# Experts stage: the down weights' loads move from SyncE's DMA queue to ScalarE's

## The chip, the cores and the metric

The program runs on one core of a Trainium2 chip. The metric is the device time of one execution in microseconds (us). Most executions of one kernel agree within 0.3%. Engines are named as in the profile: PE is TensorE, with PEld its weight loads, DVE is VectorE, ACT is ScalarE, POOL is GpSimd and SP is SyncE. SP, ACT and POOL can each issue DMA transfers, and each has a queue of its own.

## The reference, cut to what matters

One decoder layer is computed for 1056 tokens (1024 of a prompt, 32 of eight sampled sequences). It has a mixing part (a recurrent branch and windowed attention) and a mixture of 16 experts, all in fp32 with 1024 model columns. Only the experts are touched here. Each token goes to two experts. The reference computes every expert densely; the kernel computes the chosen ones only:

```
hg  = u @ w_gate[e]                  # 1024 -> 512
hu  = u @ w_up[e]                    # 1024 -> 512
act = silu(hg) * hu * weight(token, e)
out = out + act @ w_down[e]          # 512 -> 1024
```

Each of the three weight matrices of an expert has 2 MiB (512 x 1024 fp32), so 6 MiB per expert and 96 MiB for the stage.

## The kernel before

**Stages.** `program` (line 136) runs `front`, `attention`, `sampling` and `mixing` one after the other, then `experts` (line 2339) and `finish` (line 2713). The experts stage runs from about 744 us to 1291 us of the span.

**Tiles.** The (token, expert) pairs are sorted by expert into tiles of 128 rows. A tile has rows of one expert only. With this input there are 27 tiles, 0 to 26, and each expert has one, two, three or five of them, in order. Which expert a tile has is only known on the chip (`route["expert"]`), so every engine loops over tiles and asks, with `when_new` (line 2416), whether tile t has another expert than tile t - 1. If so, a block is run that makes the new expert's weights ready.

**Precision.** A product of fp32 matrices is made as three matmuls (`product`, line 2644): each operand is split in a high part, rounded by ACT (`copy` to fp32r), and a low part, the rest, subtracted by DVE. So the weights of each expert pass through these steps:

- a DMA into one raw buffer per matrix (`e_wg`, `e_wu`, `e_wd` in the profile);
- ACT's `split` and `split_down` (lines 2466 and 2474) cast the raw buffer into the high part (`e_gateh`, `e_uph`, `e_downh`), four casts a matrix;
- DVE's `rest` and `rest_down` (lines 2574 and 2581) subtract the high part from the raw buffer into the low part (`e_gatel`, `e_upl`, `e_downl`), four subtractions a matrix, each behind the cast of the same piece.

There is a single raw buffer for each matrix. It is free for the next expert's load when DVE's last subtraction of it is done (semaphores `s_wl` for gate and up, `s_dl` for down).

**A step.** The engines run in steps, one for each tile t (`pair` does two). Their order within a step is written out by hand:

- PE (line 2688): gate of tile t + 1, the transpose of tile t's hidden rows (`turn_hidden`), up of tile t + 1, first half of the transpose of tile t + 2's input (`turn`), first half of down of tile t, second half of `turn`, second half of down.
- ACT (line 2503): `hidden` (the high part `e_hTh` of tile t's transposed hidden rows), `gate_tanh` of tile t + 1, the two `y_half` of tile t - 1 (a copy out of PSUM, then the DMA of it to `scratch_y`), first `x_half` of tile t + 2, the gate split if tile t + 2 has a new expert, second `x_half`, the up split under the same condition, and last `split_down` if tile t + 1 has a new expert.
- DVE (line 2607): `hidden_rest` (the low part `e_hTl`), `gated` and `hidden` of tile t + 1, then for each `x_half` and each split of ACT its rest, with `rest_down` last.

PE's down of tile t waits for `e_hTl` of tile t (semaphore `s_hc`) and, for a new expert, for the rests of down (`s_dl`).

**The loads.** SP's program (line 2424) issues all of the weight loads. Its order is again written out: for e = 2 to 15, gate of expert e (waits for half of `s_wl` of expert e - 1), up of expert e (waits for the other half), then down of expert e - 1 (waits for `s_dl` of expert e - 2); after the loop, down of expert 15. Then SP waits for the number of pairs and stores zeros to the tiles that no token fills (line 2459). ACT's own queue carries the stores of y only (line 2501), POOL's the gathers of the tokens' rows (line 2555).

**Terms used below.** Three kinds of step are told apart. In a *double step* ACT and DVE split gate and up of one expert and down of the expert before it. There are eight: ACT's down casts start at 815.9, 872.3, 889.5, 909.3, 927.7, 946.3, 1208.1 and 1225.3 us. In a *down-only step* they split down alone: seven, at 834.4, 965.3, 1003.0, 1094.9, 1132.6, 1170.5 and 1240.6 us. The other steps have a gate and up split alone, or none.

Of the kernel before, what the change touches and what calls it, by code (L numbers as in the profile page):

```python
# [30 lines left out]
P = 128  # L31
# [20 lines left out]
NE = 16  # L52
NG = 4
FE = 512
KF = FE // P
# [17 lines left out]
def ds(a, n):  # L73
    return bass.ds(a, n)
# [2264 lines left out]
def experts(nc, a, out, dram, ident, logits, route, ew, s_rows, tables, s_tables):  # L2339
# [12 lines left out]
    with ExitStack() as ctx:  # L2352
# [5 lines left out]
        s_gu_w, s_d_w = {n: ew[f"s_{n}"] for n in ("gate", "up")}, ew["s_d"]  # L2358
# [27 lines left out]
        s_dl = S("e_dl")  # L2386
# [19 lines left out]
        def each_pair(eng, fn, start=0):  # L2406

            with eng.Fori(start, FULL) as i:
                fn(2 * i)
            n = eng.value_load(route["pairs"][0:1, 0:1], min_val=FULL, max_val=PAIRED)  # L2410
            with eng.Fori(FULL, PAIRED) as i:
                with eng.If(i < n):
                    fn(2 * i)
            return 2 * n

        def when_new(eng, t, fn, *more):

            e = eng.value_load(route["expert"][0:1, ds(t, 1)], min_val=0, max_val=NE - 1)
            before = eng.value_load(route["expert"][0:1, ds(t - 1, 1)], min_val=0, max_val=NE - 1)
            with eng.If(before < e):  # L2420
                fn(e, t, *more)

        @block.sync
        def _(sp):
            def load_gate_up(e):
                for name, split in (("gate", GUC // 2), ("up", GUC)):
                    sp.wait_ge(s_wl.sem, s_wl.at(GUC * (e - 1) + split))
                    sp.dma_start(ew[name][:, :, :], a[f"w_exp_{name}"][ds(e, 1), :, :].rearrange("o (k p) f -> p (o k) f", p=P)).then_inc(s_gu_w[name].sem, s_gu_w[name].unit)

            def load_down(e):  # L2430
                if not isinstance(e, int) or e >= 1:
                    sp.wait_ge(s_dl.sem, s_dl.at(KF * e))
                sp.dma_start(ew["down"][:, :, :], a["w_exp_down"][ds(e, 1), :, :].rearrange("o (k p) f -> p (o k) f", p=P)).then_inc(s_d_w.sem, s_d_w.unit)


            load_routes(sp)
            for rows in s_rows["x1"], s_rows["u2"]:
                sp.wait_ge(rows[0].sem, rows[0].at(NT // 2 + 1))
                sp.wait_ge(rows[1].sem, rows[1].at(NT // 2))
            load_down(0)  # L2440
            sp.wait_ge(s_x[1].sem, s_x[1].at(1))
            load_gate_up(1)
            gt, lng, lnb = tables
            sp.dma_start(gt[:, :], dram["mod"][0:1, (NMOD - 1) * D:NMOD * D].to_broadcast([P, D])).then_inc(s_tables.sem, s_tables.unit)
            sp.dma_start(lng[:, :], a["ln2_g"].rearrange("(o n) -> o n", o=1).to_broadcast([P, D])).then_inc(s_tables.sem, s_tables.unit)
            sp.dma_start(lnb[:, :], a["ln2_b"].rearrange("(o n) -> o n", o=1).to_broadcast([P, D])).then_inc(s_tables.sem, s_tables.unit)
            with sp.Fori(2, NE) as e:
                load_gate_up(e)
                load_down(e - 1)
            load_down(NE - 1)  # L2450

            sp.wait_ge(s_ready.sem, s_ready.at(1))
            n = sp.value_load(route["pairs"][0:1, 0:1], min_val=FULL, max_val=PAIRED)
            sp.wait_ge(s_zero.sem, s_zero.at(1))
            with sp.Fori(FULL + 1, PAIRED + 1) as i:
                with sp.If(i > n):
                    for par in range(2):
                        for half in range(2):
                            sp.dma_start(dram["y"][ds((2 * i - 1 + par) * P, P), half * 512:(half + 1) * 512], zero[:, :]).then_inc(s_un.sem, s_un.unit)
                with sp.If(i <= n):  # L2460
                    sp.sem_inc(s_un.sem, 4 * s_un.unit)
            sp.wait_ge(s_un.sem, s_un.at(4 * (PAIRED - FULL)))

        @block.scalar
        def _(act):
            def split(e, t, name):
                done = s_ga if name == "gate" else s_up
                act.wait_ge(s_gu_w[name].sem, s_gu_w[name].at(e + 1))
                act.wait_ge(done.sem, done.at(t))
                act.sem_inc(s_pass, 1)  # L2470
                for k in range(0, KD, 2):
                    nc.scalar.copy(w[name][H_][:, k:k + 2, :], ew[name][:, k:k + 2, :]).then_inc(s_wh.sem, s_wh.unit)  # L2472

            def split_down(e, t):
                act.wait_ge(s_d_w.sem, s_d_w.at(e + 1))
                act.wait_ge(s_dn.sem, s_dn.at(2 * t))
                act.sem_inc(s_pass, 1)
                for k in range(KF):
                    nc.scalar.copy(w["down"][H_][:, k, :], ew["down"][:, k, :]).then_inc(s_dh.sem, s_dh.unit)  # L2479

            def x_half(t, par, half):
                act.wait_ge(s_t.sem, s_t.at(2 * t + half + 1))
                act.wait_ge(s_up.sem, s_up.at(t - 1))
                nc.scalar.copy(xT[H_][:, par, 4 * half:4 * half + 4, :], psT[:, :, :]).then_inc(s_xh.sem, s_xh.unit)  # L2484

            def gate_tanh(t, par):
                act.wait_ge(s_ga.sem, s_ga.at(t + 1))
                act.wait_ge(s_h1.sem, s_h1.at(t))
                nc.scalar.activation(th[:, :], psG[:, par, 0, :], ACT.Tanh, scale=0.5).then_inc(s_th.sem, s_th.unit)

            def hidden(t, par):
                act.wait_ge(s_ht.sem, s_ht.at(t + 1))
                act.wait_ge(s_dn.sem, s_dn.at(2 * (t - 1)))
                nc.scalar.copy(hT[H_][:, par, :, :], psH[:, :, :]).then_inc(s_hh.sem, s_hh.unit)

            def y_half(t, half):
                act.wait_ge(s_dn.sem, s_dn.at(2 * t + half + 1))
                act.wait_ge(s_o[half].sem, s_o[half].at(t))
                nc.scalar.copy(y[:, half, :], psY[:, half, :]).then_inc(s_y.sem, s_y.unit)
                act.wait_ge(s_y.sem, s_y.at(2 * t + half + 1))  # L2500
                act.dma_start(dram["y"][ds(t * P, P), half * 512:(half + 1) * 512], y[:, half, :]).then_inc(s_o[half].sem, s_o[half].unit)

            def pair(t0):
                for par in range(2):
                    t = t0 + par
                    hidden(t, par)
                    gate_tanh(t + 1, 1 - par)
                    if not isinstance(t, int) or t >= 1:
                        y_half(t - 1, 0)
                        y_half(t - 1, 1)  # L2510
                    x_half(t + 2, par, 0)
                    when_new(act, t + 2, split, "gate")
                    x_half(t + 2, par, 1)
                    when_new(act, t + 2, split, "up")
                    when_new(act, t + 1, split_down)

            exponentials(act)
            split(0, 0, "gate")
            split(0, 0, "up")
            x_half(0, 0, 0)  # L2520
            x_half(0, 0, 1)
            x_half(1, 1, 0)
            x_half(1, 1, 1)
            split_down(0, 0)
            act.wait_ge(s_ready.sem, s_ready.at(1))
            gate_tanh(0, 0)
            when_new(act, 1, split, "gate")
            when_new(act, 1, split, "up")
            pair(0)
            t = each_pair(act, pair, 1)  # L2530
            hidden(t, 0)
            y_half(t - 1, 0)
            y_half(t - 1, 1)
            y_half(t, 0)
            y_half(t, 1)
            for p in range(2):
                act.wait_ge(s_o[p].sem, s_o[p].at(t + 1))
            act.sem_inc(s_pass, 1)

        @block.gpsimd  # L2540
# [413 lines left out]
```

## Time and profile before

| | |
|---|---|
| median of 3 runs | 1365.11 us (1361.82 to 1368.63) |
| the profiled execution, its own time | 1364.86 us |
| its span, first to last instruction | 1363.0 us |
| mean granted TensorE clock | 0.931 of full speed |
| PE busy over the span | 1191.4 us, 87% |
| DVE busy | 745.4 us, 55% |
| ACT busy | 577.3 us, 42% |
| 16 loads of each of the three weight matrices | 2048 KB each |

The profile is of one execution. A row of the list of instructions in order of time has the start in us from the span's start, the duration in us, engine, line, operation, output<-input and shapes, and in brackets how long the engine had been idle before it and what released it. Successive instructions of one kind are merged in one row ("x4"), with the duration of them all. A queue's row ("SPq", "ACTq") is an instruction of the engine's sequencer, such as the issue of a DMA. Matmuls overlap: one of 512 columns lasts some 0.40 us in the records while the next begins 0.23 us after it.

### The profile page before, as it was taken

To read this page: it belongs to the slowest core of one execution; us is meant where nothing else is said; L and a number is where in the kernel's file an instruction comes from. 1 tells how busy PE (TensorE), PEld (TensorE's weight loads), DVE (VectorE), ACT (ScalarE), POOL (GpSimd) and SP (SyncE) were. 2 spreads that over 40 slices of the span, in tenths; PEclk is the share of its full clock that TensorE was granted. 3 is DMA by queue.
4 is the path that set the end of the run, shared out by engine and by line. 5 is a ranking of instruction groups with operands and counts; after the bars stand their busy time and mean duration, and the time that the engine had idled before them with its cause. 6 is when DMAs were issued, how large, how long until landed. Compare 5 with 4: busy or idle time off the path is not lost. (4 is left out here: it accounts for less than half of the span.)

```text
span 1363.0 us, 20902 instructions
## 1 busy us (share of the span) xinstructions
PE 1191.4 (87%) x6933; PEld 904.2 (66%) x6934; DVE 745.4 (55%) x1247; ACT 577.3 (42%) x845; POOL 139.6 (10%) x129
## 2 busy tenths in 40 slices
PE   5699899999799979879993499999999999999672
PEld 3699777876355658437872377777778877778530
DVE  3357534433456747536645686799521455574157
ACT  2556442111355644322333165678521455573133
POOL 0000000000000000002331200101000000010064
PEclk8799899999799989969996699999999999999886
DMA  9995931259669948975325585999541555595193
GB/s 332 356 313 207 347 118 57 78 200 309 253 213 360 313 129 282 304 213 180 137 100 186 184 332 213 389 380 399 209 186 62 212 199 204 209 377 200 58 383 118
DMA packets 102028, 316.94 MB, mean 233 GB/s; under 512 B 12845, under 2 KB 21533, under 8 KB 95290
## 3 DMA queue, kind: packets, MB, share of 16 engines
q1 hardware_dynamic: 85146, 273.97, 57.6%
q0 software_dynamic: 6432, 23.33, 4.7%
q10 hardware_dynamic: 10384, 18.76, 3.7%
q8 instruction: 41, 0.67, 0.2%
q14 instruction: 25, 0.20, 0.1%
HBM read 281.22 MB, written 101.93 MB: 281 GB/s over the span
## 5 line engine op out<-in xcount | busy, mean ns | idle before, releaser
L2584 DVE TENSOR_TENSOR e_downl<-e_wd,e_downh 128x1024 fp32r<-128x1024 f32 x64 | 74.1, 1220 | 63.4 <-ACT e_downh L2479 63.4
L2646 PE MATMUL e_psY<-e_downh,e_hTh 128*128 128x512 f32 x216 | 91.2, 422 | 13.7 <-DVE e_hTl L2605 12.3
L2479 ACT CAST e_downh<-e_wd 128x1024 fp32r<-128x1024 f32 x64 | 62.4, 1048 | 68.3 <-DMA e_wd<-in_w_exp_down 68.3
L552 PE MATMUL n_psA<-n_wh,u_h 128*128 128x512 f32 (+1 forms) x216 | 88.1, 408 | 0.4 <-DVE n_wl L811 0.4
L2646 PE MATMUL e_psG<-e_gateh,e_xTh 128*128 128x512 f32 x216 | 86.5, 400 | 2.0 <-DVE e_gatel L2578 2.0
L2646 PE MATMUL e_psG<-e_uph,e_xTh 128*128 128x512 f32 x216 | 87.8, 406 | 0.2 <-issue 0.2
L2647 PE MATMUL e_psY<-e_downh,e_hTl 128*128 128x512 f32 x216 | 86.1, 399 | 0.0
L2648 PE MATMUL e_psY<-e_downl,e_hTh 128*128 128x512 f32 x216 | 86.0, 398 | 0.0
L554 PE MATMUL n_psA<-n_wh,u_l 128*128 128x512 f32 (+1 forms) x216 | 86.0, 398 | 0.0
L2647 PE MATMUL e_psG<-e_gateh,e_xTl 128*128 128x512 f32 x216 | 85.9, 398 | 0.0
L2648 PE MATMUL e_psG<-e_gatel,e_xTh 128*128 128x512 f32 x216 | 85.9, 398 | 0.0
L553 PE MATMUL n_psA<-n_wl,u_h 128*128 128x512 f32 (+1 forms) x216 | 85.4, 395 | 0.0
L2647 PE MATMUL e_psG<-e_uph,e_xTl 128*128 128x512 f32 x216 | 85.3, 395 | 0.0
L2648 PE MATMUL e_psG<-e_upl,e_xTh 128*128 128x512 f32 x216 | 85.2, 395 | 0.0
L2578 DVE TENSOR_TENSOR e_gatel<-e_wg,e_gateh 128x1024 fp32r<-128x1024 f32 x64 | 74.1, 1220 | 17.1 <-ACT e_gateh L2472 17.1
L2484 ACT CAST e_xTh<-e_psT 128x512 fp32r<-128x512 f32 x56 | 32.7, 584 | 107.7 <-PE e_psT L2641 99.8
L2578 DVE TENSOR_TENSOR e_upl<-e_wu,e_uph 128x1024 fp32r<-128x1024 f32 x64 | 73.9, 1217 | 0.0
L2472 ACT CAST e_gateh<-e_wg 128x1024 fp32r<-128x1024 f32 x64 | 62.4, 1047 | 13.2 <-issue 12.7
L2589 DVE TENSOR_TENSOR e_xTl<-e_psT,e_xTh 128x512 fp32r<-128x512 f32 x56 | 38.6, 689 | 46.9 <-ACT e_xTh L2484 46.9
L2472 ACT CAST e_uph<-e_wu 128x1024 fp32r<-128x1024 f32 x64 | 62.4, 1050 | 3.2 <-DMA e_wu<-in_w_exp_up 3.2
L2646 PEld LDWEIGHTS e_psY<-e_downh,e_hTh 128*128 128x128 f32 x216 | 41.3, 191 | 24.6 <-DVE e_downl L2584 11.0
L2552 POOL COPY e_ids<-ids 128x1 int32 (+1 forms) x28 | 15.1, 541 | 413.5 <-PE e_psT L2641 409.1
(406 smaller groups left out, 2608.3 us busy)
## 6 DMA issues: line engine op xcount, KB each, us to landing
e_wg<-in_w_exp_gate SPq DMA_DIRECT2D x16, 2048.0 KB
e_wu<-in_w_exp_up SPq DMA_DIRECT2D x16, 2048.0 KB
e_wd<-in_w_exp_down SPq DMA_DIRECT2D x16, 2048.0 KB, 14.2
out_k_s<-in_cache_win_k SPq DMA_DIRECT2D x8, 4088.0 KB, 21.9
out_v_s<-in_cache_win_v SPq DMA_DIRECT2D x8, 4088.0 KB, 34.7
a_wring<-in_w_ada SPq DMA_DIRECT2D x16, 1024.0 KB, 5.5
scratch_y<-e_y ACTq DMA_DIRECT2D x54, 256.0 KB, 4.1
n_wr<-in_w_in SPq DMA_DIRECT2D x20, 512.0 KB, 7.8
```

Source lines behind the costliest of these rows:

```text
L552: nc.tensor.matmul(dst, lh, rh, start=(k == 0), stop=False)
L553: nc.tensor.matmul(dst, lh, rl, start=False, stop=False)
L554: last = nc.tensor.matmul(dst, ll, rh, start=False, stop=(k == KD - 1))
L2472: nc.scalar.copy(w[name][H_][:, k:k + 2, :], ew[name][:, k:k + 2, :]).then_inc(s_wh.sem, s_wh.unit)
L2479: nc.scalar.copy(w["down"][H_][:, k, :], ew["down"][:, k, :]).then_inc(s_dh.sem, s_dh.unit)
L2484: nc.scalar.copy(xT[H_][:, par, 4 * half:4 * half + 4, :], psT[:, :, :]).then_inc(s_xh.sem, s_xh.unit)
L2578: nc.vector.tensor_tensor(w[name][L_][:, 2 * i:2 * i + 2, :], ew[name][:, 2 * i:2 * i + 2, :], w[name][H_][:, 2 * i:2 * i + 2, :], ALU.sub ...
L2584: nc.vector.tensor_tensor(w["down"][L_][:, k, :], ew["down"][:, k, :], w["down"][H_][:, k, :], ALU.subtract).then_inc(s_dl.sem, s_dl.unit)
L2589: nc.vector.tensor_tensor(xT[L_][:, par, blocks, :], psT[:, :, :], xT[H_][:, par, blocks, :], ALU.subtract).then_inc(s_tc.sem, s_tc.unit)
L2646: nc.tensor.matmul(dst, left[H_], right[H_], start=first, stop=False)
L2647: nc.tensor.matmul(dst, left[L_], right[H_], start=False, stop=False)
L2648: return nc.tensor.matmul(dst, left[H_], right[L_], start=False, stop=last)
```

## The change

`load_down` goes from SP's program. SP issues the down load of expert 0 and no other; gate and up stay as they were. ACT's `split_down` gets three lines behind its four casts: a wait until DVE has done all of the four subtractions of this expert's down weights, a computed number `following` (e + 1, and for e = 15, 15 again), and the load of that expert's down weights on ACT's queue. So one load more is issued than before, a second one of expert 15. At its end ACT waits for that too.

```diff
-            def load_down(e):
-                if not isinstance(e, int) or e >= 1:
-                    sp.wait_ge(s_dl.sem, s_dl.at(KF * e))
-                sp.dma_start(ew["down"][:, :, :], a["w_exp_down"][ds(e, 1), :, :].rearrange("o (k p) f -> p (o k) f", p=P)).then_inc(s_d_w.sem, s_d_w.unit)
-
...
-            load_down(0)
+            sp.dma_start(ew["down"][:, :, :], a["w_exp_down"][0, :, :].rearrange("(k p) f -> p k f", p=P)).then_inc(s_d_w.sem, s_d_w.unit)
             sp.wait_ge(s_x[1].sem, s_x[1].at(1))
             load_gate_up(1)
...
             with sp.Fori(2, NE) as e:
                 load_gate_up(e)
-                load_down(e - 1)
-            load_down(NE - 1)
...
                 for k in range(KF):
                     nc.scalar.copy(w["down"][H_][:, k, :], ew["down"][:, k, :]).then_inc(s_dh.sem, s_dh.unit)
+                act.wait_ge(s_dl.sem, s_dl.at(KF * (e + 1)))
+                following = nc.s_assert_within(e + 1 - (e + 1) // NE, 0, NE - 1, skip_runtime_bounds_check_because="e is below NE")
+                act.dma_start(ew["down"][:, :, :], a["w_exp_down"][ds(following, 1), :, :].rearrange("o (k p) f -> p (o k) f", p=P)).then_inc(s_d_w.sem, s_d_w.unit)
...
             for p in range(2):
                 act.wait_ge(s_o[p].sem, s_o[p].at(t + 1))
+            act.wait_ge(s_d_w.sem, s_d_w.at(NE + 1))
             act.sem_inc(s_pass, 1)
```

## Rows read from the trace of the kernel before

**Rows 1.** The page's costliest groups: busy us, mean ns, idle before and its releaser.
```profile
L2479 ACT CAST e_downh<-e_wd 128x1024 fp32r<-128x1024 f32 x64 | 62.4, 1048 | 68.3 <-DMA e_wd<-in_w_exp_down 68.3
```

**Rows 2.** Waits of PE from 960 to 1180 us: us in total, times, longest.
```profile
PE e_psY L2646 <- DVE e_hTl L2605: 5.8, 5, 1.4
```

**Rows 3.** Busy time by stretch: PE, PEld, DVE, ACT, POOL, granted clock, DMA share, GB/s.
```profile
878.00:953.00 75.00, 73.58 (x337) 59.06 (x338) 68.68 (x71) 59.48 (x73) 8.58 (x8) 1.00 1.03 392
1010.00:1082.00 72.00, 72.00 (x337) 58.49 (x336) 22.73 (x29) 20.91 (x32) 5.05 (x8) 1.00 0.28 92
```

**Rows 4.** PE in order of time: first down matmul of tiles 4, 8, 10, 11, 12.
```profile
878.86 0.50 PE L2646 MATMUL e_psY<-e_downh,e_hTh 128*128 128x512 f32 x1 [1.24 <-DVE e_hTl L2605]
...
952.81 0.49 PE L2646 MATMUL e_psY<-e_downh,e_hTh 128*128 128x512 f32 x1
...
989.91 0.48 PE L2646 MATMUL e_psY<-e_downh,e_hTh 128*128 128x512 f32 x1
...
1009.53 0.50 PE L2646 MATMUL e_psY<-e_downh,e_hTh 128*128 128x512 f32 x1 [1.28 <-DVE e_hTl L2605]
...
1027.64 0.48 PE L2646 MATMUL e_psY<-e_downh,e_hTh 128*128 128x512 f32 x1
```

**Rows 5.** All down loads (e_wd): from issue to landing.
```profile
DMA to landing us min/median/max: 8.1/14.2/18.1
```

**Rows 6.** ACT in order of time: a down-only step, and the next step's hidden cast.
```profile
993.43 0.59 ACT L2484 CAST e_xTh<-e_psT 128x512 fp32r<-128x512 f32 x1 [2.64 <-PE e_psT L2641]
1002.98 3.90 ACT L2479 CAST e_downh<-e_wd 128x1024 fp32r<-128x1024 f32 x4 [8.97 <-DMA e_wd<-in_w_exp_down]
...
1021.99 0.59 ACT L2494 CAST e_hTh<-e_psH 128x512 fp32r<-128x512 f32 x1 [8.34 <-PE e_psH L2674]
```

**Rows 7.** ACT's sequencer by line: duration ns min/median/max, first and last start.
```profile
L2418 ACTq TENSOR_LOAD <-expert_i x80: 272/280/757, 783.4 to 1274.1; - x80
L2419 ACTq TENSOR_LOAD <-expert_i x80: 271/278/533, 784.2 to 1274.6; - x80
L2501 ACTq DMA_DIRECT2D scratch_y<-e_y x54: 338/343/372, 821.3 to 1288.7; - x54
L2501 ACTq FUSED_REGOPS  x52: 37/47/56, 839.8 to 1288.6; - x52
```

**Rows 8.** ACT in order of time, a double step's end and the next one's start.
```profile
909.31 3.90 ACT L2479 CAST e_downh<-e_wd 128x1024 fp32r<-128x1024 f32 x4 [1.91 <-DMA e_wd<-in_w_exp_down]
913.11 0.58 ACT L2494 CAST e_hTh<-e_psH 128x512 fp32r<-128x512 f32 x1
...
916.69 0.59 ACT L2484 CAST e_xTh<-e_psT 128x512 fp32r<-128x512 f32 x1 [0.68 <-ACT e_y L2499]
918.19 3.90 ACT L2472 CAST e_gateh<-e_wg 128x1024 fp32r<-128x1024 f32 x4 [0.91 <-issue]
```

**Rows 9.** DVE in order of time, the same steps.
```profile
914.95 0.68 DVE L2605 TENSOR_TENSOR e_hTl<-e_psH,e_hTh 128x512 fp32r<-128x512 f32 x1
...
919.27 4.64 DVE L2578 TENSOR_TENSOR e_gatel<-e_wg,e_gateh 128x1024 fp32r<-128x1024 f32 x4 [1.27 <-ACT e_gateh L2472]
...
933.50 0.69 DVE L2605 TENSOR_TENSOR e_hTl<-e_psH,e_hTh 128x512 fp32r<-128x512 f32 x1
```

**Rows 10.** SP in order of time: two issues of the down load.
```profile
915.19 0.37 SPq L2433 DMA_DIRECT2D e_wd<-in_w_exp_down  x1
...
1077.09 1.17 SPq L2433 DMA_DIRECT2D e_wd<-in_w_exp_down  x1
```

**Rows 11.** DVE in order of time: the down rest of the second double step.
```profile
873.40 4.63 DVE L2584 TENSOR_TENSOR e_downl<-e_wd,e_downh 128x1024 fp32r<-128x1024 f32 x4 [1.57 <-ACT e_downh L2479]
```

**Rows 12.** DVE, ACT and PE at the start of the stage.
```profile
784.68 4.63 DVE L2584 TENSOR_TENSOR e_downl<-e_wd,e_downh 128x1024 fp32r<-128x1024 f32 x4 [0.26 <-ACT e_downh L2479]
...
787.87 3.89 ACT L2472 CAST e_gateh<-e_wg 128x1024 fp32r<-128x1024 f32 x4
...
791.09 0.50 PE L2646 MATMUL e_psG<-e_gateh,e_xTh 128*128 128x512 f32 x1 [2.02 <-DVE e_gatel L2578]
```

**Rows 13.** PE's last tile in order of time, and the stretch behind it (columns of rows 3).
```profile
1279.69 0.79 PE L2646 MATMUL e_psY<-e_downh,e_hTh 128*128 128x512 f32 x1 [3.66 <-DVE e_hTl L2605]
...
1279.70:1285.00 5.30, 5.30 (x13) 4.14 (x14) 0.00 (x0) 0.16 (x1) 0.00 (x0) 0.50 0.25 93
```

## The prediction

> **What bounds the kernel now.** I began with the page's costliest groups. Beside the down casts stands the longest wait that has to do with the moved load: ACT stood idle for 68.3 us in all, fifteen times, until a down load had landed [rows 1]. That looks like much to win, but ACT isn't the bound. So the next view is what PE itself waited for. From 960 to 1180 us, with five of the down-only steps, PE waited 5.8 us in all for the low part of the hidden rows [rows 2]. Then the busy times of two stretches. From 1010 to 1082 us, where nearly no weights are split, PE is busy all of the time and DMA for 0.28. From 878 to 953 us, four double steps in a row, PE is still busy for 73.58 of 75 us, but DVE for 68.68, and the DMA share is 1.03 at 392 GB/s [rows 3]. Three resources are near their end there, and the order between them decides. The list of PE's down matmuls gives the length of a step: 18.11 us where nothing is late (1009.53 to 1027.64), 19.62 us for a down-only step (989.91 to 1009.53), and (952.81 - 878.86)/4 = 18.49 us for a double step [rows 4].
>
> **What is removed: down behind gate and up on SP.** A down load took 8.1 us at best and 14.2 in the median, 18.1 at worst [rows 5]. In a down-only step gate and up of the next expert stand ahead of it, so ACT waits 8.97 us for it, and PE comes to wait [rows 4, 6]. After the change it is issued one or more steps earlier and will be there. Is ACT's new wait covered in such a step? The second x_half starts at 993.43. Behind it come two questions for a new expert, each with two loads of about 0.28 us and their register work, some 2.5 us in all [rows 6, 7]. The casts then run from 995.9 to 999.8. DVE follows 1.1 us behind with 4.6 us of work and ends at 1001.6. With 1.2 us for the new link (below) ACT is free at 1002.8. The transposed hidden rows are ready 12.46 us behind the down start (1021.99 - 1009.53), here at 1002.4, and PE wants the result at 989.91 + 18.11 = 1008.0 [rows 4, 6]. The cast needs 1.6 us to reach PE, so 3.6 us of cover are left, and this wait costs nothing. A PE wait of 1.28 us made the step 1.51 us longer, so five with 5.8 us give back **-6.8 us**. The other two down-only steps (tiles 2 and 24) show no wait worth counting. These rows say that the load is late by its place in the order. The Trainium skill (DMA: Bandwidth & Descriptors, "Issuing engines are not separate DMA queues") speaks against the move: transfers begun by different engines run on the same 16 DMA engines, and spreading them saves issue time only. Taken alone that would strike out the 6.8 us and make the sum 24.8.
>
> **What is added: a wait on ACT for DVE, and behind it everything that ACT does next.** ACT runs in order. In a double step DVE is the slower of the two, since its four subtractions take 4.63 us and ACT's four casts 3.90. The cast of the hidden rows started at 913.11, the moment the down casts ended, while DVE was still on the down rests until about 914.95 [rows 8, 9]. That overlap goes. Now ACT's chain begins when DVE has ended, and the next rests can't begin before ACT's gate casts. The loop in a double step becomes: hidden cast to first x_half 3.58 us (913.11 to 916.69, with tanh, two copies of y and two stores between), to the gate casts 1.50 (918.19), to DVE's gate rests 1.08 (919.27), and from there without a data wait to the end of the down rests 14.23 (933.50): together 20.39 us [rows 8, 9]. To this comes the new link, from DVE's end to the hidden cast. SP took 0.2 us from there to its issue (914.95 to 915.19), the issue takes 0.34 to 0.37 [rows 7, 10], `following` needs some five register instructions of 0.04 us and gaps, about 0.3, and the next step's own waits and every second time the loop's end, which were hidden under the casts, about 0.3. I take 1.2 us. No row shows the link whole: below, semaphore and issue alone give 0.7, and above, an issue that is held up like the one of 1.17 us [rows 10] gives 1.9. I take the middle since the issue has the queue nearly to itself. A double step then has 20.39 + 1.2 = 21.6 us against 18.49, or 3.1 more. It holds for steps that follow another double one: tiles 5, 6, 7, 8 and 23, **+15.5 us**.
>
> The three first ones (tiles 1, 4, 22) start from PE, not from ACT's chain. There the down rests end 1.3 us earlier, since the casts no longer wait for data (DVE idled 1.57 before them [rows 11]), but from their end to PE it takes 1.2 + 1.6 = 2.8 us in place of 0.83 (873.40 + 4.63 = 878.03, PE at 878.86 [rows 4, 11]). Three times 0.7 is **+2.0 us** (rounded).
>
> **At the start** ACT's split of down for expert 0 now waits until 784.68 + 4.63 = 789.31 [rows 12]. With the issue it is 789.9, and only then come the tanh and two value loads with their register work (1.5 us [rows 7]), so expert 1's gate casts start at 791.4, not 787.87. DVE follows by 1.1, its first piece takes 1.2, and PE begins at 793.8 in place of 791.09 [rows 12]: **+2.7 us**, with no cover, as PE idles there already.
>
> **TensorE's clock.** PE's 3.66 us of idleness at the last tile came with a fall of the granted clock to 0.50, the 1.2 GHz level. The 13 matmuls behind it took 5.3 us, where 13 at 0.23 take 3.0 [rows 13]: 2.3 us. The 2.02 us idle at the start left the clock alone [rows 3, 12]. It becomes 4.7 us, so I charge **+2.3 us**. In a lengthened double step PE idles about 3.3 us. If the clock falls there, the next double step hides it, as PE has 3.5 us to spare, but not the step behind a run (tiles 9 and 24). Between 2.02 and 3.66 the rows decide nothing; 3.3 is nearer the upper one, its fall may still not come each time, so I charge one of two, **+2.3 us**.
>
> **Costed at nothing.** The added load of 2 MiB and ACT's last wait: the load is issued in the step of tile 24, some 40 us before the stage's end, and takes 18.1 us at worst [rows 5]. The stores of y now stand behind a down load on ACT's queue: they have a whole step until ACT asks for them. SP's zero stores start earlier, beside down of expert 15, which has a long step to arrive. SP's queue loses 15 loads and gains nothing that waits.
>
> **The sum:** 15.5 + 2.0 - 6.8 + 2.7 + 2.3 + 2.3 = +18.0 us. The profiled execution took 1364.86 us (span 1363.0 and 1.9 around it), 0.25 below the median of the runs, so the forecast is **1382.9 us**.
>
> **Rivals.** *The wait is covered everywhere (faster).* If DVE ended its down rests before PE has the next hidden rows ready, 12.46 us into a step, less the link of 1.2, double steps would fall to 18.1: -6.8, -2.0 for five times 0.39, -2 for the three first ones, +5.0 at the start, so 1359. Against it: DVE is busy for 68.68 of 75 us and ended 0.8 us before PE's start, some 17 us into the step [rows 3, 11]. Chance 0.05.
>
> *The loss is largely absorbed.* ACT might catch up with its shorter chain, so that a double step loses about 1 us, not 3.1, and no clock falls: 18.0 - 10.5 - 4.6 = +2.9, 1368. Nothing there [rows 8, 9] has such slack except the 1.3 us idle before the gate rests, and that is in my sum. Chance 0.10.
>
> *Shared transfers make up late.* In double steps the DMA share is 1.03 [rows 3]. A down load that runs beside up instead of behind it could hold up by some 6 us; 3.1 are hidden by the longer step, 3 are not: 5 x 3 more, 1398. For it is the full DMA, against it that a longer step asks for less per us. The Trainium skill (DMA: Bandwidth & Descriptors, "Queues, rings and completion order") has each DMA engine take packets from its queues in turn, which is this sharing; no row of before shows two loads of weights on two queues. Chance 0.08.
>
> *The change doesn't do what it says.* The down load still lands late in down-only steps and the 6.8 us stay: 1390. Chance 0.04. The forecast itself has 0.73.
>
> **The numbers.** With the link at 0.7 (eight times -0.5), and no fall of the clock at all, +9.4 is left, 1374; with it at 1.9 and both falls behind runs, +25.9, 1391. I let the range reach a little over both ends, for the spread of the runs below and a part of the shared transfers above: 1372 to 1393. About 0.5%, 6.8 us, is what a measurement can tell from no change. Slower by more: 0.73 + 0.08 + 0.04 = 0.85; within it 0.10; faster 0.05.
>
> **What would show it.** ACT's wait for down data shrinks from 68.3 us to a few, and in its place ACT idles before the hidden cast, released by DVE's down rests, in the double steps. PE's down starts of tiles 4 to 8 lie 21.6 us apart. The five waits of PE [rows 2] are gone, PE's waits for the low hidden rows grow to some 3.3 us each in double steps, and gate of tile 1 starts near 794. The forecast is wrong if the distance in double steps stays under 19 us, if up casts wait for data, or if down-only steps still last over 19 us.

## The result

| kernel | median | spread | ratio to before, 95% interval |
|---|---|---|---|
| before | 1365.41 us | 1361.82 to 1368.63 (6 runs) | |
| changed | 1382.37 us | 1376.92 to 1390.64 (6 runs) | 1.0122 [1.0092, 1.0153] |
| changed, a second set | 1385.78 us | 1382.69 to 1387.49 (4 runs) | 1.0136 [1.0093, 1.018] |

The change makes the kernel slower by 17.0 us (by 19.7 in the second set, whose median of the kernel before is 1366.1). The forecast was 1382.9 us, 18.0 more than the profiled execution of before.

The changed kernel's profile is of an execution above its median: 1390.64 us, span 1388.7. It isn't fit for a comparison of spans. PE's first transpose of the stage is at 769.14 us before and at 777.27 after, though the stages ahead are the same. So all distances below are taken from that transpose, and the stage's length from there to the finish stage's first instruction: 523.3 us before, 540.8 after, **+17.4**. The finish takes 70.6 us in both.

### The profile page after: what moved, and what is told of

Same layout as the page of the kernel before. It is cut to its first block and busy times, and to the rows that moved or that the text cites. A ratio compares the mean times of both kernels' runs of the same rounds, so it can differ in the third digit from the quotient of the medians.

```text
span 1388.7 us, 20909 instructions
## 1 busy us (share of the span) xinstructions
PE 1204.2 (87%) x6933; PEld 910.6 (66%) x6934; DVE 746.5 (54%) x1247; ACT 578.4 (42%) x845; POOL 138.0 (10%) x129
## 5 line engine op out<-in xcount | busy, mean ns | idle before, releaser
L2472 ACT CAST e_downh<-e_wd 128x1024 fp32r<-128x1024 f32 x64 | 62.4, 1050 | 19.9 <-PE e_psY L2645 15.0
L2490 ACT CAST e_hTh<-e_psH 128x512 fp32r<-128x512 f32 x27 | 15.8, 587 | 107.7 <-PE e_psH L2671 53.4
```

## The profile after

The page's group of the down casts:

```profile
L2472 ACT CAST e_downh<-e_wd 128x1024 fp32r<-128x1024 f32 x64 | 62.4, 1050 | 19.9 <-PE e_psY L2645 15.0
```

The 68.3 us that ACT waited before these casts, for down data [rows 1], are down to 19.9. Of those, 15.0 are spent until PE is done with the down weights of the expert before (`e_psY`), and 4.9 are a single wait for data. What the change aimed at has happened, and the kernel is slower. PE's waits at the five down starts of tiles 4 to 8 (sum, count, longest) name ACT's copy of y, where the prediction had DVE's low part of the hidden rows:

```profile
PE e_psY L2643 <- ACT e_y L2495: 10.2, 5, 2.4
```

Busy time by stretch (columns of [rows 3]); the third is the start of a double step:

```profile
893.00:979.00 86.00, 77.02 (x337) 59.89 (x338) 68.30 (x69) 58.99 (x73) 6.42 (x8) 0.98 0.95 342
1035.00:1107.00 72.00, 72.00 (x337) 58.47 (x335) 22.15 (x29) 20.80 (x32) 5.05 (x8) 1.00 0.31 103
894.30:897.60 3.30, 3.30 (x10) 2.42 (x9) 0.76 (x2) 1.73 (x3) 0.00 (x0) 0.50 1.02 415
```

The double steps need 86 us for what took 75, with nearly the same busy time of DVE and ACT (68.30 and 58.99 against 68.68 and 59.48) and less of the DMA engines: no engine works more, the chain between them has become longer. PE's down starts of tiles 4 to 8 (tile 7's, at 957.18, is left out) and of 10 and 11 answer to [rows 4]:

```profile
893.15 0.50 PE L2643 MATMUL e_psY<-e_downh,e_hTh 128*128 128x512 f32 x1 [2.16 <-ACT e_y L2495]
...
914.37 0.49 PE L2643 MATMUL e_psY<-e_downh,e_hTh 128*128 128x512 f32 x1 [1.31 <-ACT e_y L2495]
...
935.94 0.49 PE L2643 MATMUL e_psY<-e_downh,e_hTh 128*128 128x512 f32 x1 [2.40 <-ACT e_y L2495]
...
978.75 0.50 PE L2643 MATMUL e_psY<-e_downh,e_hTh 128*128 128x512 f32 x1 [2.36 <-ACT e_y L2495]
...
1016.53 0.48 PE L2643 MATMUL e_psY<-e_downh,e_hTh 128*128 128x512 f32 x1
...
1034.62 0.48 PE L2643 MATMUL e_psY<-e_downh,e_hTh 128*128 128x512 f32 x1
```

They lie 21.22 and 21.57 us apart by turns, 21.40 in the mean ((978.75 - 893.15)/4), where it was 18.49. The down-only step of tile 11 has 18.09 us, not 19.62. ACT in a double step, with the new issue (L2475), to set beside [rows 8]:

```profile
904.75 3.88 ACT L2472 CAST e_downh<-e_wd 128x1024 fp32r<-128x1024 f32 x4
912.14 0.42 ACTq L2475 DMA_DIRECT2D e_wd<-in_w_exp_down  x1
912.67 0.59 ACT L2490 CAST e_hTh<-e_psH 128x512 fp32r<-128x512 f32 x1 [4.04 <-DVE e_downl L2581]
...
916.17 0.59 ACT L2480 CAST e_xTh<-e_psT 128x512 fp32r<-128x512 f32 x1 [0.66 <-ACT e_y L2495]
917.58 3.91 ACT L2465 CAST e_gateh<-e_wg 128x1024 fp32r<-128x1024 f32 x4 [0.82 <-issue]
...
933.25 0.42 ACTq L2475 DMA_DIRECT2D e_wd<-in_w_exp_down  x1
934.24 0.59 ACT L2490 CAST e_hTh<-e_psH 128x512 fp32r<-128x512 f32 x1 [4.67 <-issue]
```

and DVE over the same time, to set beside [rows 9]:

```profile
907.23 4.63 DVE L2581 TENSOR_TENSOR e_downl<-e_wd,e_downh 128x1024 fp32r<-128x1024 f32 x4
913.29 0.69 DVE L2602 TENSOR_TENSOR e_hTl<-e_psH,e_hTh 128x512 fp32r<-128x512 f32 x1 [1.43 <-ACT e_hTh L2490]
...
918.66 4.63 DVE L2575 TENSOR_TENSOR e_gatel<-e_wg,e_gateh 128x1024 fp32r<-128x1024 f32 x4 [1.18 <-ACT e_gateh L2465]
...
928.35 4.63 DVE L2581 TENSOR_TENSOR e_downl<-e_wd,e_downh 128x1024 fp32r<-128x1024 f32 x4
```

Read across: ACT's casts end at 908.6, DVE's rests at 911.86 (907.23 + 4.63), the issue comes at 912.14 and the hidden cast at 912.67, 4.04 us after ACT had last worked. From DVE's end to the hidden cast it is 0.81 us here and 1.26 in the next step (932.98 to 934.24), where the loop's end lies between; PE's two distances differ too, by 0.35. PE is released by the first copy of y (`e_y`), which follows the hidden cast by two instructions (a first copy, of the tile before, is what PE needs before it may write `e_psY` again).

A down-only step, to set beside [rows 6]:

```profile
1022.91 3.90 ACT L2472 CAST e_downh<-e_wd 128x1024 fp32r<-128x1024 f32 x4 [2.28 <-PE e_psY L2645]
1028.91 0.42 ACTq L2475 DMA_DIRECT2D e_wd<-in_w_exp_down  x1
1029.44 0.59 ACT L2490 CAST e_hTh<-e_psH 128x512 fp32r<-128x512 f32 x1 [2.63 <-PE e_psH L2671]
```

Down data are there. The cast starts 2.87 us behind the second x_half (1020.04), and PE doesn't feel the wait for DVE: the hidden cast is 12.91 us behind tile 10's down start, 0.45 later than the 12.46 read from [rows 4, 6], and still 5.18 us ahead of tile 11's, of which the way to PE needs 1.6. Last the start of the stage, to set beside [rows 12], DVE first:

```profile
792.99 4.63 DVE L2581 TENSOR_TENSOR e_downl<-e_wd,e_downh 128x1024 fp32r<-128x1024 f32 x4 [0.25 <-ACT e_downh L2472]
```

then ACT:

```profile
797.66 0.42 ACTq L2475 DMA_DIRECT2D e_wd<-in_w_exp_down  x1
...
799.82 3.89 ACT L2465 CAST e_gateh<-e_wg 128x1024 fp32r<-128x1024 f32 x4 [1.01 <-issue]
```

and PE:

```profile
802.17 0.80 PE L2643 MATMUL e_psG<-e_gateh,e_xTh 128*128 128x512 f32 x1 [3.23 <-DVE e_gatel L2575]
```

Gate of tile 1 starts 24.90 us behind the first transpose (802.17 - 777.27) where it was 21.95 (791.09 - 769.14), and its first matmul lasts 0.80 us, not 0.50: the granted clock is 0.50 there.

## The experiments

Two theories were set against each other. A: ACT's wait for DVE costs, since it takes away the overlap of ACT's next work with DVE's rests. B: the load's new queue costs, by sharing the DMA engines with gate and up or by its issue on ACT. Each kernel is timed beside the kernel before. The table gathers what the steps show in each profile: the distance from the first transpose to tile 0's down start, the mean double step (tiles 4 to 8), the down-only step of tile 11, and the stage.

| kernel | median us | ratio, 95% | to tile 0 | double | down-only | stage |
|---|---|---|---|---|---|---|
| before | | | 34.0 | 18.49 | 19.62 | 523.3 |
| changed | 1382.4 | 1.0122 [1.0092, 1.0153] | 38.5 | 21.40 | 18.09 | 540.8 |
| changed, second profile | 1385.8 | 1.0136 [1.0093, 1.018] | 38.4 | 21.40 | 18.09 | 540.5 |
| e1, wait alone | 1399.5 | 1.0199 [1.0157, 1.0241] | 38.1 | 20.90 | 20.54 | 554.1 |
| e2, SP by steps | 1360.6 | 0.9958 [0.9934, 0.9982] | 34.3 | 19.21 | 18.09 | 520.3 |
| e3, POOL's queue | 1362.7 | 0.9955 [0.993, 0.998] | 34.2 | 21.09 | 18.09 | 527.7 |
| e4, start undone | 1381.8 | 1.0092 [1.0075, 1.011] | 34.1 | 21.41 | 18.09 | 536.8 |
| e5, ACT, later place | 1381.7 | 1.0117 [1.0084, 1.015] | 34.3 | 20.19 | 18.09 | 531.7 |
| e5, second profile | 1376.5 (1 run) | | 34.0 | 21.54 | 18.09 | 537.7 |
| e6, e2 and the wait | 1378.8 | 1.0101 [1.0065, 1.0138] | 37.8 | 20.82 | 18.09 | 534.1 |
| e7, e2 again | 1360.8 | 0.9953 [0.9932, 0.9975] | 33.9 | 18.76 | 18.09 | 516.3 |

**e1: the wait alone.** The kernel before with one wait more; nothing is moved.

```diff
                 for k in range(KF):
                     nc.scalar.copy(w["down"][H_][:, k, :], ew["down"][:, k, :]).then_inc(s_dh.sem, s_dh.unit)
+                act.wait_ge(s_dl.sem, s_dl.at(KF * (e + 1)))
+                act.sem_inc(s_pass, 1)
```

> The kernel before, with ACT's wait for DVE's down rests behind the down casts and nothing else: SP still issues every load. Theory A (the loss is ACT's wait for DVE, which sets the pace of double steps): double steps of about 20.9 us (20.39 and a link of some 0.5, as no issue stands in it), the down-only steps longer than before by about 1.2 us each, since the data come as late as before and the hidden cast now comes behind the rests; start of the stage 2 to 4 us later. Together about +25 us, 1390. Theory B (the loss comes from the two queues sharing the DMA engines, or from issuing on ACT): no loss, 1365, double steps of 18.5 us.

Theory A's numbers: double steps of 20.90 us and the start 4.1 us later, with every load still on SP. The total, 1399.5, is 9 us over what A gave. The down-only steps aren't the reason (20.54 us for tile 11, against 19.62 before), but the steps behind them are longer too: 18.79 for tile 12, and 19.67 behind tiles 16, 18 and 20, where the granted clock falls just behind the down start. The first of these three stretches (columns of [rows 3]):

```profile
1128.70:1132.00 3.30, 3.30 (x10) 2.54 (x9) 1.23 (x2) 1.56 (x3) 0.00 (x0) 0.50 0.42 159
```

ACT's waits from 790 to 1290 us:

```profile
ACT e_downh L2479 <- DMA e_wd<-in_w_exp_down: 53.4, 9, 8.8
...
ACT e_hTh L2496 <- DVE e_downl L2586: 40.9, 14, 4.2
```

and ACT's timeline in a down-only step:

```profile
1026.61 3.91 ACT L2479 CAST e_downh<-e_wd 128x1024 fp32r<-128x1024 f32 x4 [8.84 <-DMA e_wd<-in_w_exp_down]
1032.51 0.58 ACT L2496 CAST e_hTh<-e_psH 128x512 fp32r<-128x512 f32 x1 [2.00 <-DVE e_downl L2586]
```

Here the two waits stand one behind the other: first for the data, then for DVE. Most of the loss in the change's double steps (2.41 of 2.91 us) is in this run, without a new queue or an issue on ACT.

**e2 and e7: the early load without the wait.** All loads stay on SP, but SP walks the tiles as the other engines do (`e + 1` stands here without the bounds that the kernel asserts for it).

```diff
-            with sp.Fori(2, NE) as e:
-                load_gate_up(e)
-                load_down(e - 1)
-            load_down(NE - 1)
+            load_down(1)
+            sp.wait_ge(s_ready.sem, s_ready.at(1))
+            def next_gate_up(e, t):
+                with sp.If(e < NE - 1):
+                    load_gate_up(e + 1)
+            def next_down(e, t):
+                with sp.If(e < NE - 1):
+                    load_down(e + 1)
+            def pair(t0):
+                for par in range(2):
+                    when_new(sp, t0 + par + 2, next_gate_up)
+                    when_new(sp, t0 + par + 1, next_down)
+            when_new(sp, 1, next_gate_up)
+            each_pair(sp, pair)
```

> All loads on SP as before, but SP walks the tiles like the other engines and issues each load in the order in which the buffers come free, so down is issued in the step in which the present down weights were split, ahead of the next gate and up in down-only steps. No wait on ACT. Theory A: double steps stay at 18.5 us, the waits of PE in down-only steps go (18.1 us each), start as before: about -6 us, 1359. Theory B: the same, since nothing shares queues and ACT issues nothing; this run tells whether the gain of the early load can be had without the loss. If the early load were worth nothing: 1365.

> The kernel of e2 again, unchanged, with more rounds: is it faster than the kernel before by more than the measurement is uncertain? From e2: ratio 0.996, 1361 us. Also whether its double steps are again uneven (18.2 and 20.9 us).

Both times faster than the kernel before by the medians of the same set, by 6.3 us (1366.9 less 1360.6) and 4.5 (1365.3 less 1360.8), with intervals that exclude 1: this version beats both kernels. The start is as before, and PE's waits from 960 to 1216 us, where [rows 2] had 5.8 us up to 1180, are in e7:

```profile
PE e_psY L2658 <- DVE e_hTl L2617: 0.6, 1, 0.6
```

The double steps are 19.21 and 18.76 us, a little over before's 18.49 and over the 18.5 that both theories gave, and differ between the two executions.

**e3: another engine issues at the same moment, from another queue.** The changed kernel, with POOL waiting for DVE and loading. Expert 0's down load gets a semaphore of its own, and POOL waits for the last load in place of ACT.

```diff
-                act.wait_ge(s_dl.sem, s_dl.at(KF * (e + 1)))
...
-                act.dma_start(ew["down"]...)
...
+            def next_down(e, t):
+                pool.wait_ge(s_dl.sem, s_dl.at(KF * (e + 1)))
...
+                pool.dma_start(ew["down"]...)
+
             def pair(t0):
                 for par in range(2):
                     fetch(t0 + par, par)
+                    when_new(pool, t0 + par - 3, next_down)
```

> The change, but POOL waits for DVE's down rests and issues the next down load on its own queue, in place of ACT. So the load still shares the DMA engines with gate and up from another queue, at the same moment, and ACT has no wait. Theory A: as e2, about 1359, double steps near 18.5 us. Theory B (sharing): double steps stay at 21.4 us and the time near 1378 to 1382.

The times are with theory A, 0.9955. The profile is of this kernel's slowest execution of seven (1372.8 us) and shows what B had named, too: double steps of 21.09 us. But this is a mean of two kinds, 24.07 and 23.80 us by turns with 18.38 and 18.11, where the change has 21.22 and 21.57, and the cause isn't the change's. ACT's waits from 862 to 948 us:

```profile
ACT e_uph L2466 <- DMA e_wu<-in_w_exp_up: 13.8, 3, 6.7
```

POOL's issue in one of these steps:

```profile
880.51 0.78 POOL L2557 DMA_DIRECT2D e_wd<-in_w_exp_down  x1 [11.93 <-DVE e_downl L2588]
```

and ACT's timeline behind it:

```profile
893.56 3.88 ACT L2466 CAST e_uph<-e_wu 128x1024 fp32r<-128x1024 f32 x4 [6.73 <-DMA e_wu<-in_w_exp_up]
```

The down load, issued while up was still under way on SP's queue, made up 6.7 us late: in e2 and e7, where down stands behind up on one queue, no up cast waits over 1.8 us. In the changed kernel ACT's up casts wait for data once in the steps of tiles 4 to 8, for 1.2 us, though its down load too is issued 4.8 us behind up's (907.34 and 912.14). Sharing is real, and the change's longer step hides it. What it costs e3 in an execution near the median isn't in a profile.

**e4: the start undone.** The changed kernel, with expert 0's wait and load taken off ACT and SP loading down of expert 1.

```diff
+                if isinstance(e, int):
+                    return
                 act.wait_ge(s_dl.sem, s_dl.at(KF * (e + 1)))
...
+            sp.wait_ge(s_dl.sem, s_dl.at(KF))
+            sp.dma_start(ew["down"][:, :, :], a["w_exp_down"][1, :, :]...)
             with sp.Fori(2, NE) as e:
                 load_gate_up(e)
```

> The change, but for expert 0: its split has no wait for DVE and no load on ACT, SP issues down of expert 1. Theory A: gate of tile 1 starts as early as before, relative to the stage's first transpose (22.0 us behind it, 24.9 with the change), and the granted clock doesn't fall there: about 4.4 us less than the change, 1378. If the start's loss is hidden later: no less than the change.

Tile 0's down starts 34.1 us behind the first transpose, as before, and the clock stays up:

```profile
789.00:812.00 23.00, 20.98 (x97) 16.75 (x96) 19.30 (x21) 15.45 (x19) 1.14 (x2) 1.00 1.00 378
```

The stage is 4.0 us shorter than the change's. The median (1381.8) misses the 1378 and hardly shows it against 1382.4 and 1385.8. The ratios point the right way, 1.0092 against 1.0122 and 1.0136, but their intervals overlap: four microseconds are too few for these spreads, so the price of the start rests on the profiles.

**e5: on ACT's queue, in a later place.** Wait and load moved into the next step, behind the two stores of y, where DVE has ended. ACT asks once more in every step whether the expert is new.

```diff
+            def next_down(e, t):
...
                     if not isinstance(t, int) or t >= 1:
                         y_half(t - 1, 0)
                         y_half(t - 1, 1)
+                        when_new(act, t, next_down)
+                    else:
+                        next_down(0, 0)
```

> The change, with ACT's wait for DVE and its load moved from behind the down casts to the next step, behind the two stores of y: the same queue, the same engine, the same number of loads, but by then DVE has ended. Theory A (ACT's place in the order): start as before, down-only steps 18.1 us, double steps 19.0 us if no data are late; ACT no longer waits for DVE. Theory C (added after the POOL run, where up casts twice waited 6.7 us for data while a down load shared the DMA engines): once ACT's wait is gone, up casts wait for data again, and the double steps average 19 to 21 us. Together 1362 to 1370. Theory B (issuing on ACT is what costs): as the change, 1382.

> The kernel of e5, unaltered, for a second profile: its profiled execution was the fastest of five and 7 us below their median. If the steps vary from one execution to the next by how the loads share the DMA engines, the distances of the double steps differ from the first profile's; if the stages ahead vary, only the start moves.

This missed. The start is as A says, and so are the down-only steps of tiles 11, 16, 18 and 20, but the time is 1381.7. Tile 1 takes 23.85 us, the double steps 19.59, 20.66, 19.47 and 21.03 in one profile and 23.51, 20.38, 22.24 and 20.03 in the other. Two rows of the first:

```profile
816.41 3.89 ACT L2465 CAST e_uph<-e_wu 128x1024 fp32r<-128x1024 f32 x4 [6.55 <-DMA e_wu<-in_w_exp_up]
...
906.00 0.59 ACT L2477 CAST e_xTh<-e_psT 128x512 fp32r<-128x512 f32 x1 [2.94 <-issue]
```

Up is late by 6.5 us beside a down load, as in e3, and the questions for a new expert with the issue cost some 2.2 us between a store of y and x_half. The two profiled executions took 1374.6 and 1376.5 us, the other four 1380.4 to 1383.5. What those four spent more is not in a profile, and stays open; so B, whose 1382 is this run's time, isn't refuted by it. The steps show two causes, data and ACT's extra work, and neither is the wait for DVE.

**e6: one queue, with the wait.** e2 with e1's two lines.

> All loads on SP in the order in which the buffers come free (as in e2), plus ACT's wait for DVE's down rests behind the down casts. One queue for the weights, no issue on ACT. Theory A: start some 4 us later than e2, five double steps of about 20.9 in place of 18.1 to 20.9, down-only steps 18.1 us, no data late: about 15 us more than e2, 1376, close to the change. If a part of the change's loss comes from sharing or from the issue, it is missing here.

1378.8 us, 18 more than e2. DVE's rests in a double step:

```profile
922.15 4.63 DVE L2598 TENSOR_TENSOR e_downl<-e_wd,e_downh 128x1024 fp32r<-128x1024 f32 x4
```

and on ACT the hidden cast behind them:

```profile
927.52 0.59 ACT L2508 CAST e_hTh<-e_psH 128x512 fp32r<-128x512 f32 x1 [4.16 <-DVE e_downl L2598]
```

This is the change without second queue and without issue on ACT, and it has its shape: start 37.8, double steps 20.82, down-only 18.09. What remains, 0.58 us a double step, sits where ACT's issue and `following` stand: from DVE's end to the hidden cast it is 0.20 and 0.73 us by turns here, 0.81 and 1.26 with the change. By single profiles the whole stage is 6.7 us shorter than the change's (534.1 against 540.8), so theory B has a small part of the loss. The main one is settled by e2 and e6, which differ in the wait alone (18 us), and by e1: the wait brings the loss, the early load the gain.

**The change once more.**

> The changed kernel, unaltered, for a second profile and more times. The first profile is of an execution 8 us above the median, and its stage of experts begins 8.1 us later than before's. If that is a variation of the stages ahead, which the change doesn't touch, the distance from the stage's first transpose to the finish stage's first instruction is again near 540.8 us (before: 523.3) while the start moves; if it belongs to the change, the stage starts late again.

The first transpose came at 773.83 us, the stage took 540.5 us, and the double steps 21.22, 21.57, 21.23 and 21.56, to 0.01 us those of the first profile. The start moved by 3.4 us from one profile to the other while the stage stayed, and both lie within what the eleven profiles show (766.4 to 777.3 us, with e4 and e5 at 772.4, 769.4 and 766.4), so nothing ties the late start of the first to the change.

## Why the prediction was right, term by term

Measured from the two profiles, all aligned on the first transpose:

| term | forecast | measured |
|---|---|---|
| start, wait and clock | +2.7 and +2.3 | +4.5 (2.95 to gate of tile 1, 1.5 more to tile 0) |
| first of the double steps (tiles 1, 4, 22) | +2.0 | +1.8 |
| five double steps behind another | +15.5 | +14.5 |
| five down-only steps | -6.8 | -6.1 for four of them |
| steps behind a run (tiles 9 and 24), charged as clock | +2.3 | +0.7 and +1.5 (tile 9 is the fifth down-only step, its gain in it) |
| all other steps | 0 | +0.7 (0.6 of it in tile 3's) |
| sum (of terms not rounded) | +18.0 | +17.4 |

The mechanism is the forecast's. The sum is closer than its parts, since their misses have both signs: the start and the loop lost 1.5 us less than forecast, and 0.7 came in steps charged at nothing.

**The loop.** 20.39 us from ACT's and DVE's rows plus a link of 1.2 gave 21.6; it is 21.40. The link was the one part that no row showed, bounded at 0.7 and 1.9 and taken at 1.2. It measures 0.81 and 1.26 by turns, 1.03 in the mean. It stands in the sum eight times, so its two bounds make more than half of the distance from +9.4 to +25.9.

**PE's waits.** One sign of the forecast failed: PE was to wait some 3.3 us for the low part of the hidden rows in each double step. It waits 2.0 us in the mean, and for ACT's copy of y. That copy stands behind the same hidden cast, and from the cast to PE it is 1.70 us (912.67 to 914.37) where the prediction had 1.6 by way of DVE, so the other path costs the sum next to nothing.

**The early load.** What was said of down-only steps holds for tiles 11, 16, 18 and 20: no wait of PE, ACT's wait for DVE covered, 18.09 us a step. e2 and e7 show the early load as a gain of its own, some 5 us in all. So the rule that transfers from several engines only save issue time (the Trainium skill, DMA: Bandwidth & Descriptors, "Issuing engines are not separate DMA queues") does not decide here: the gain came from the load's moment, and SP alone could have it.

**The start.** Forecast 793.8 in before's time for gate of tile 1; 802.17 less the 8.13 that the stage began later is 794.0. The clock fell as forecast, but costs 1.5 us there, not 2.3: each stretch at the 1.2 GHz level in these steps is 3.4 us long, where the row it was sized by had 5.3 us [rows 13]. PE's idle time before it is 3.23 us, not 4.7, since the clock had fallen once before, in up of tile 0:

```profile
791.90:795.20 3.30, 3.30 (x9) 2.63 (x8) 2.90 (x3) 3.30 (x5) 0.97 (x1) 0.50 1.05 393
```

That first fall costs nothing, as PE has to wait behind it anyway, and it isn't the change's: e2 has it too (0.50 from 788.9 to 792.2 us).

**The clock in the double steps.** It fell behind tile 4's down start (the third stretch above, 0.50) and behind tile 8's, with which the run ends, and not between, though PE's wait before tile 6 (2.40 us) is longer than that before tile 4 (2.16). So the length of the wait, by which the prediction judged it, doesn't tell here whether a fall follows. The first row holds the three steps between, the second the 5 us behind tile 8's start, the third the steps of tiles 23 and 24:

```profile
914.37:979.00 64.63, 57.11 (x253) 44.07 (x254) 51.15 (x52) 44.15 (x54) 4.84 (x6) 1.00 0.96 345
...
978.70:983.70 5.00, 4.95 (x17) 3.97 (x18) 1.65 (x3) 1.17 (x2) 0.00 (x0) 0.66 1.04 408
...
1236.00:1277.00 41.00, 37.73 (x169) 29.34 (x170) 25.48 (x28) 22.52 (x29) 2.81 (x4) 1.00 0.76 277
```

Tile 5's step is no longer than tile 7's (21.22 and 21.24 us), so the next double step does hide a fall, as forecast. Tiles 9 and 24 take 19.69 and 19.59 us where 18.09 is the floor. The charge for them, one fall in two at 2.3 us, is 0.8 us under what was measured (3.1 us, with tile 9's gain of 0.9 counted as early load), and its cause holds for one of the two alone. Tile 9 had a fall. Tile 24 had none, and is as long. In e6 neither has one and both take 18.8, so some 0.7 us of each need no fall. With tile 24, PE stood idle before the second half of tile 23's down, and the trace names no releaser:

```profile
1261.88 0.50 PE L2643 MATMUL e_psY<-e_downh,e_hTh 128*128 128x512 f32 x1 [0.89 <-issue]
```

The second profile has 0.96 us there. What held PE stays open.

**The rivals.** Covered everywhere, and largely absorbed, are refuted by the 21.40 us. Shared transfers making up late is the rival that was half right: e3 and e5 show up 6.5 to 6.7 us late, the size given, and such a thing is what the Trainium skill's account leads to (DMA: Bandwidth & Descriptors, "Queues, rings and completion order": each DMA engine takes packets from its queues in turn). It was wrong for the change, where the longer loop gives more time than was reckoned: up casts wait 1.4 us for data in the whole stage, and 1.6 before. The change does what it says.

## What to carry to other kernels

A wait put on an engine that runs in order costs what stands behind it, not what it waits for: look at how far that engine runs ahead of the one it now follows, and add the part of the loop that loses its overlap. When a load comes late because of its place in a queue, first mend the order in which the idle issuing engine goes through its work, before the issue moves to a busy one. And a step that takes as long as another may have another cause: read who released the wait in each.

## What was not expected

- Where ACT's wait sets the pace, the stage is the same to 0.3 us in two executions (540.8 and 540.5); without that wait it varies more (531.7 and 537.7 in e5, 520.3 and 516.3 in e2 and e7). That the transfers make the difference is a guess from two profiles of each.
- The stages ahead of the experts, the same in all of these kernels, take from 766.4 to 777.3 us to the first transpose in the eleven profiles. That alone is 0.8% of the span, so spans of single executions can't be compared more closely.
- A store of y lands after 6.9 us in the median with the change, and after 4.1 before. The down load on the same queue isn't the reason: with all loads on SP and the wait (e6) it is 6.9 us too.
